# Where the operands of float32r matrix products begin in SBUF, in a two-layer encoder step

**Profiler page.** The page is one execution under the profiler, slowest core; times in us unless marked ns, Lnnn a source line. Parts: engine busy times, 40 slices in busy tenths (PEclk is TensorE's granted clock), DMA queues, the critical chain, the costliest instruction groups (busy, mean ns, idle before and its releaser), DMA issues.

```text
span 1212.8 us, 23272 instructions
## 1 busy us (share of the span) xinstructions
PE 1179.7 (97%) x8952; PEld 1169.9 (96%) x8952; DVE 798.1 (66%) x1177; ACT 582.0 (48%) x860; POOL 177.7 (15%) x204
## 2 busy tenths in 40 slices
PE   7999999999999999999999999999996999999996
PEld 6999999999989999999999999999996999999996
DVE  7666645677758566665886665557888866555566
ACT  6444434466645444433564444335674544444353
POOL 3000002211223000012220000111245300000122
PEclk9999999999999999999999999999998999999998
DMA  6544444743335544344464444455442554544542
GB/s 218 189 158 157 148 162 149 268 139 106 105 137 185 173 158 158 137 165 167 152 209 160 155 169 141 147 183 190 143 153 88 183 175 171 172 145 136 182 144 94
DMA packets 36187, 193.20 MB, mean 159 GB/s; under 512 B 3840, under 2 KB 6160, under 8 KB 23328
## 3 DMA queue, kind: packets, MB, share of 16 engines
q1 hardware_dynamic: 35088, 187.86, 45.9%
q0 software_dynamic: 1040, 4.51, 1.1%
HBM read 188.78 MB, written 3.58 MB: 159 GB/s over the span
## 4 chain that ended last, share of the span: by engine, by line
PE 87%; DVE 6%; issue 2%; ACT 2%; DMA 1%; POOL 1%; SPq 0%; DVEq 0%; POOLq 0%; ACTq 0%
PE bank L1119 29%; PE bank L1121 28%; PE bank L1120 28%; DVE w_lo L758 2%; DMA raw<-in_up 1%; ACT w_hi L498 1%; DVE u_ext L897 1%; POOL gated L446 1%; DVE xg_lo L767 1%; PE bank L1150 0%; DVE y_lo L888 0%; DVE u_ext L899 0%; DMA raw<-in_lru_o 0%; POOL a_square L446 0%; PE bank L1134 0%
## 5 line engine op out<-in xcount | busy, mean ns | idle before, releaser
L498 ACT ACTIVATE w_hi<-raw 128x1024 fp32r<-128x1024 f32 (+2 forms) x410 | 370.5, 927 | 343.6 <-PE bank L1121 326.5
L758 DVE TENSOR_TENSOR w_lo<-raw,w_hi 128x1024 fp32r<-128x1024 f32 (+2 forms) x410 | 458.4, 1136 | 89.7 <-ACT w_hi L498 86.8
L1119 PE MATMUL bank<-xg_hi,w_hi 128*128 128x288 f32 x1536 | 458.9, 299 | 9.4 <-DVE w_lo L789 8.0
L1120 PE MATMUL bank<-xg_lo,w_hi 128*128 128x288 f32 x1536 | 454.3, 296 | 0.0
L1121 PE MATMUL bank<-xg_hi,w_lo 128*128 128x288 f32 x1536 | 452.9, 295 | 0.0
L1119 PEld LDWEIGHTS bank<-xg_hi,w_hi 128*128 128x128 f32 x1536 | 289.0, 188 | 11.5 <-issue 8.3
L1121 PEld LDWEIGHTS bank<-xg_hi,w_lo 128*128 128x128 f32 x1536 | 290.4, 189 | 0.0
L1120 PEld LDWEIGHTS bank<-xg_lo,w_hi 128*128 128x128 f32 x1536 | 289.6, 189 | 0.4
L1119 PE MATMUL bank<-h_hi,w_hi 128*128 128x288 f32 x704 | 208.4, 296 | 0.0
L1120 PE MATMUL bank<-h_lo,w_hi 128*128 128x288 f32 x704 | 207.7, 295 | 0.0
L1121 PE MATMUL bank<-h_hi,w_lo 128*128 128x288 f32 x704 | 207.0, 294 | 0.0
(11 more groups left out here) (181 smaller groups left out, 1258.3 us busy)
## 6 DMA issues: line engine op xcount, KB each, us to landing
raw<-in_up SPq DMA_DIRECT2D x85, 1024.0 KB, 4.9
raw<-in_down SPq DMA_DIRECT2D x64, 704.0 KB, 4.1
raw<-in_qkv SPq DMA_DIRECT2D x24, 512.0 KB, 4.7
raw<-in_ple SPq DMA_DIRECT2D x16, 640.0 KB, 3.9
raw<-in_lru_in SPq DMA_DIRECT2D x6, 1024.0 KB, 4.9
raw<-in_lru_o SPq DMA_DIRECT2D x8, 640.0 KB, 4.0
raw<-in_wo SPq DMA_DIRECT2D x4, 1024.0 KB, 5.5
raw<-in_lru_g SPq DMA_DIRECT2D x4, 1024.0 KB, 5.0
```

Of the source, the lines that this page charges most:

```text
L498: nc.scalar.activation(w_hi[slot][:, cols], raw[slot][:, cols], ACT.Copy).then_inc(w_hi_done, 1)
L758: nc.vector.tensor_tensor(w_lo[slot][:, cols], raw[slot][:, cols], w_hi[slot][:, cols].bitcast(F32), ALU.subtract).then_inc(w_lo_done, 1)
L1119: nc.tensor.matmul(out, w_hi[slot][:, cols], hi[:, k, 0:width], start=start, stop=False)
L1120: nc.tensor.matmul(out, w_hi[slot][:, cols], lo[:, k, 0:width], start=False, stop=False)
```

**Timings so far.**

- time before, median of 3: 1214.26 us (1214.23 to 1216.38)
- the profiled execution's own time: 1214.89 us
- its span: 1212.8 us
- mean granted TensorE clock: 0.991
- TensorE matmul busy: 1179.7 us, 97% of the span
- VectorE, ScalarE, GpSimd busy: 66%, 48%, 15%
- mean busy share of the DMA engines, over slices: 0.4 to 0.7 mostly

**Computes.**

```python
def swiglu(x, w_gate, w_up, w_down):
    return (jax.nn.silu(x @ w_gate) * (x @ w_up)) @ w_down
...
def lru_mixer(xn, h0, conv0, w_in, conv_w, conv_b, w_a, b_a, w_x, b_x, lam, w_o):
    gx = xn @ w_in
    gate = jax.nn.gelu(gx[..., :D_RNN])
    u = gx[..., D_RNN:]
...
    r = jax.nn.sigmoid(jnp.einsum('btnj,njk->btnk', cb, w_a).reshape(B, T, D_RNN) + b_a)
    gin = jax.nn.sigmoid(jnp.einsum('btnj,njk->btnk', cb, w_x).reshape(B, T, D_RNN) + b_x)
...
    y = (h.astype(xn.dtype) * gate) @ w_o
...
def layer_forward(x, p_i, norm_g, w1g, w1u, w1d, w2g, w2u, w2d, w_pe, w_pg, mix):
    x = x + 0.5 * swiglu(rmsnorm(x, norm_g[0]), w1g, w1u, w1d)
    y, st = mix(rmsnorm(x, norm_g[1]))
    x = x + y
    x = x + 0.5 * swiglu(rmsnorm(x, norm_g[2]), w2g, w2u, w2d)
    x = x + (p_i @ w_pe) * jax.nn.sigmoid(rmsnorm(x, norm_g[3]) @ w_pg)
    return x, st
```

**Modification.**

`behind` makes a tensor 16 words (64 bytes) longer than it needs to be and hands out the part that begins `gap` words behind its start; `operand` does that for an activation and gives it its chunks. The gaps are 0, 4, 8 or 12 words, so 0, 16, 32 or 48 bytes. The rows of these activation chunks (288 words) and of the weight tiles (128 words) are multiples of 64 bytes, so every chunk and tile of a tensor begins at the same place relative to 64. The two weight slots now have different gaps, and so have high and low parts. `y`, `c` and `p` keep their places. No instruction is added or removed.

```diff
--- before.py
+++ after.py
@@ -161,10 +161,20 @@
 
 
         x = sb("x_res", [P, KD, TOK])
-        xg_main = (sb("xg_hi", [P, KD, TOK], F32R), sb("xg_lo", [P, KD, TOK], F32R))
+        def behind(gap, name, size, scope=ctx):
+
+            return sb(name, [P, 16 + size], F32R, scope)[:, gap:gap + size]
+
+        def operand(gap, name, chunks, scope=ctx):
+
+            return behind(gap, name, chunks * TOK, scope).rearrange("p (k t) -> p k t", k=chunks)
+
+
         raw = [sb(f"raw{i}", [P, 2 * KD * P]) for i in range(2)]
-        w_hi = [sb(f"w_hi{i}", [P, 2 * KD * P], F32R) for i in range(2)]
-        w_lo = [sb(f"w_lo{i}", [P, 2 * KD * P], F32R) for i in range(2)]
+        xg_main = (operand(4, "xg_hi", KD), operand(4, "xg_lo", KD))
+        w_hi, w_lo = [behind(0, "w_hi0", 2 * KD * P)], [behind(8, "w_lo0", 2 * KD * P)]
+        w_hi.append(behind(4, "w_hi1", 2 * KD * P))
+        w_lo.append(behind(4, "w_lo1", 2 * KD * P))
         vecs = sb("vecs_sb", [P, sum(VECS.values())])
         vec, at = {}, 0
         for n, w in VECS.items():
@@ -190,14 +200,14 @@
 
 
         with ExitStack() as scope:
-            h_hi = sb("h_hi", [P, KF, TOK], F32R, scope)
-            h_lo = sb("h_lo", [P, KF, TOK], F32R, scope)
-            xg_side = (sb("xg_side_hi", [P, KD, TOK], F32R, scope), sb("xg_side_lo", [P, KD, TOK], F32R, scope))
+            h_hi = operand(8, "h_hi", KF, scope)
+            h_lo = operand(0, "h_lo", KF, scope)
+            xg_side = (operand(12, "xg_side_hi", KD, scope), operand(4, "xg_side_lo", KD, scope))
             p_raw = sb("p_raw", [P, 2 * KP, TOK], F32, scope)
             first_squares = sb("first_squares", [P, KD // 2, TOK], F32, scope)
         with ExitStack() as scope:
-            o_hi = sb("o_hi", [P, KD, TOK], F32R, scope)
-            o_lo = sb("o_lo", [P, KD, TOK], F32R, scope)
+            o_hi = operand(12, "o_hi", KD, scope)
+            o_lo = operand(8, "o_lo", KD, scope)
             q_all = sb("q_all", [P, PAIRS, TOK], F32, scope)
             k_all = sb("k_all", [P, PAIRS, KEYS], F32, scope)
             v_all = sb("v_all", [P, PAIRS, 3 * P], F32, scope)
```

**Predicted.** The prediction took TensorE to bound the kernel from end to end. Its one term, 8460 products x 1.0 ns = 8.5 us saved, gave 1206 us, between 1188 and 1221.

**Effect.** New time over old: 0.998, so close to no change.

With the change the kernel takes 1212.63 us (median of 20 runs) where the kernel before takes 1214.93 us (median of 20): a ratio of 0.998, 95% interval 0.9973 to 0.9986. It is faster, by about 2.3 us or 0.2%, a good quarter of the 8.5 us that were forecast. One of the 20 runs of the changed kernel took 5263 us, at the full granted clock and for a cause that is not known; without it the median is 1212.53 us, and the ratio leaves it out.

A forecast was written before the change was run, and what follows sets the result against it.

The forecast's parts named there:

- That TensorE bounds the kernel, and that the change acts through the spacing of products alone: Whole kernel: last-ending chain 87% PE, nearly all split products at 133.3 ns; no instruction removed, no bytes moved, only starting places shift.
- That VectorE and ScalarE lose nothing that shows: Writes of the same tiles by DVE and ACT: 66% and 48% busy, so a small loss stays hidden.
- That a mix of places saves 1.3 ns, read from the gates: Gates' 156 products: 133.7 ns each at 292 columns against 135.0 expected, so mixed places seemed worth about 1.3 ns a product.
- The prediction's last rival: Gates: their gain is a matter of 292 columns, not place; then nothing changes; chance 0.20 for the same time.
- The term of 1.0 ns a product: All 8460 split products: 1.0 ns saved on each, set below the gates' 1.3 ns; 8.5 us in all.
- That only the moved operands shift, by their gaps: Tensor places: the change only shifts where the moving operand and the two weight tiles begin; no size given.
- The way to the other side: Weight tiles off the multiple of 64: one more fetch delays products, say 1 ns on average, giving 1223 us; slower 0.18.

The follow-up runs named there:

- the fastest kernel: Against the changed kernel: both weight slots at 16 bytes, high halves of all four moved operands at 48, low halves at 32; 1202.29 us, ratio 0.9904.

**Why the prediction was right in direction and wrong in size.**

**Main cause.** The time follows the spacing of the 8460 split products on TensorE, and that spacing changes with where the high and low halves of weights and activations begin within 256 bytes. Before the change all of them began at the same place within 256 bytes, because the sizes of the tensors are, or between two operands add up to, multiples of 256 (an activation of 8 chunks has 9216 bytes, a weight slot 8192); only the layer inputs `p` and chunks of the gates' operand `c` were elsewhere. (The chunks of an activation, 1152 bytes each, alternate by 128 bytes in every kernel here.) In that layout the products ran at 133.3 ns. The change gives each pair of activation and weight slot another set of places, with mean spacings from 131.8 to 133.8 ns; the mean of all products is 132.95 ns, 0.33 ns less, which times 8460 is 2.8 us, against 2.3 us measured. The evidence has two sides. With the change's order of tensors but all halves lengthened by 256 bytes, so that they begin at the same place within 256 again, the kernel took 1214.8 us, ratio 1.0004 (0.9994 to 1.0013), at 133.3 ns. With the old order and only the low halves moved 128 bytes away, it took 1205.9 us, ratio 0.9931 (0.9915 to 0.9948), at 132.2 ns.

**That TensorE bounds the kernel, and that the change acts through the spacing of products alone:** right. Chain, counts and idle times stayed nearly as they were, and over ten kernels that differ only in where tensors lie the time goes with the mean spacing, 12.6 us for 1.53 ns. The clock does not explain it: the mean granted clock was 0.991 before, 0.993 with the change and 0.990 in the fastest kernel, and the distances at its lower level, 240 ns, are left out of the means. Nor do writes of other engines: the products (some 1700 in each trace) during whose spacing neither VectorE nor ScalarE nor GpSimd ran an instruction took 133.3 ns before, 132.8 with the change and 131.7 in the fastest kernel. The Trainium skill, "TensorE: Matmul & The Clock Gate", section "Back-to-back issue gap", says that in a stream of weight loads and matmuls both operations set the spacing. The trace agrees: from a kernel with every gap at 0 to one with the change's gaps on the weights alone the FFN's up products went from 132.3 ns in both weight slots to 130.2 in one and 133.3 in the other.

**That VectorE and ScalarE lose nothing that shows:** right. A write of `w_hi` by ScalarE took 927 ns before and after, one of `w_lo` by VectorE 1136 ns before and 1123 after.

**That a mix of places saves 1.3 ns, read from the gates:** wrong, and this is the step that failed. It compared the gates' 133.7 ns at 292 columns with 135.0 ns, scaled up from 133.3 ns at 288 columns by the time of four columns. With all halves at the same place within 256 bytes, the gates ran at 133.3 ns with 292 columns too. Four more columns cost nothing there, so the gates of the kernel before were not 1.3 ns cheap but 0.3 ns dear (20.85 us for 156 products against 20.80 us). They held no evidence of a gain from place, and that the time fell all the same was luck as far as this row goes. The prediction's last rival, that the gates' figure is a matter of 292 columns, was right about the gates; its end, that then nothing changes, did not come. A nearer row in the same trace was that of the layer inputs, which began off the common place: 132.0 ns on average, though only six products at a time.

**The term of 1.0 ns a product:** mis-sized as well; it measured 0.33 ns. It treated the place as something each product has by itself, with a mean that carries over. But the same gaps are good or bad with their partner: in the changed kernel `h` runs at 133.8 ns with slot 0 and at 132.1 with slot 1. Two of the heaviest pairs, the normalised input and `h` with slot 0, gained nothing and lost 0.5 ns. With `h` and the normalised input on one and the same set of places in both slots (weights 16 bytes behind a multiple of 64, high halves 48, low halves 32) the kernel took 1202.3 us, with a mean of 131.75 ns.

**That only the moved operands shift, by their gaps:** wrong too, by silence. The 16 words by which the change lengthens each tensor push every tensor behind it 64 bytes on: the low halves by 64 bytes against the high ones, slot 1 by 128 against slot 0, and `y`, `c` and `p`, which have no gap, by 384. With this lengthening, every gap at 0 and the gates' chunks at multiples of 64, the kernel took 1206.8 us, ratio 0.9942 (0.9925 to 0.9958). So the lengthening by itself gives 7 to 8 us, and with the gaps on top of it 2.3 us are left: they cost some 5 us.

**The way to the other side, a weight tile off the multiple of 64 that costs a fetch:** not seen. With the weights' gaps alone the kernel took 1204.1 us, less than the 1206.8 us with none. In the changed kernel `h` with slot 0 did lose 0.5 ns and the gates 0.9 ns against before, but the mean over all products fell by 0.33 ns where this way needs it to rise by 1 ns.

**Places are not all.** A group of products can begin with an irregular stretch before it settles into a repeating pattern. The kernel with every gap at 0, and the kernel before with its low halves moved by 64 bytes, have the same places within 256 bytes in slot 0. In the first up and down stages of both, the 19th to 30th product of a group took 131.7 ns, with the normalised input (up) as with `h` (down). But the first 18 took 133.3 ns (up) and 131.5 ns (down) in one kernel, 131.8 and 134.0 ns in the other. So a stage's mean also holds what ran ahead of each group. And the same places can settle in more than one way: in the kernel before with its low halves moved by 128 bytes, the recurrence's input product took 132.1 ns a product in a group ahead of the gates and 130.0 ns in all four groups behind them.

**Open:** which part inside TensorE or SBUF makes equal places run at 133.3 ns, what picks one of several patterns, and whether moving all halves by the same distance would matter. DMA transfers were not set apart.

**What to carry to other kernels.**

Where TensorE is bound by back-to-back products, the distance between the starts of successive matmuls is the number to watch, by operand and by weight slot; the length of a record hides it. Tensors whose sizes are all multiples of 256 bytes begin at the same place within 256; here that was the slowest layout of those tried, and moving the low halves by 128 bytes gave 0.7% without touching an instruction. Compare layouts over whole stages, since a group's first products can differ from the later ones. Don't scale a spacing by columns before a run has shown that it follows the columns.

**What the runs showed of the hardware that was not expected.**

- What a place of the moving operand is worth depends on the weights' place: in the changed kernel `h` was slower with slot 0 than with slot 1 (133.8 and 132.1 ns), `y` the other way round (131.8 and 133.8 ns). The Trainium skill, "SBUF — State Buffer", section "Who interferes with whom", gives TensorE two read ports, one for the moving operand and one for weight loads, independent of each other. Here the place of the weights alone moved the spacing of the FFN's up products from 132.3 to 130.2 or 133.3 ns; what links the two, no run here shows.
- The products settle into a repeating pattern. Distances between starts in one group of the changed kernel (normalised input, slot 0, four tiles of three products), and in one of the kernel before (two tiles), in ns; each sequence then repeats:

```
the change:  130 143 143 | 132 132 131 | 132 133 129 | 128 133 134    (sum 1600, mean 133.3)
before:      134 134 132 | 134 133 133                                (sum  800, mean 133.3)
```

- With equal places, 288 and 292 columns both take 133.3 ns (6.40 us for 48 products, 20.80 us for 156), which is 320 cycles at the granted 2.4 GHz. In the short stretches at the lower granted level, 1.2 GHz, most products followed each other every 240 ns in all ten kernels (27 of 33 before, 25 of 31 in the fastest), which is 288 columns at that clock: there no place costs or gains anything that shows.
